# A conditional encoder layer on 8 cores: w_ada contracted on TensorE, first units in two groups of four tiles

## Chip, cores and metric

The kernel runs on one Trainium2 chip with 8 cores. Each core computes one sequence of the batch with the same program; the cores do not exchange data. The time is the device time of the slowest core in microseconds.

## What is computed

One layer for each sequence of 4096 positions and width 1024. In the part that matters here, a vector `c` is turned into a shift and a scale by one third each of `w_ada`, x is normalized with them into h, and h is multiplied by the columns of `w_in`:

```python
c_act = jax.nn.silu(c)
mod = jnp.einsum("bd,de->be", c_act, w_ada[l]) + b_ada[l]
shift, scale, gate = jnp.split(mod, 3, axis=-1)
h = rms_norm(x, norm_g[l]) * (1.0 + scale[:, None, :]) + shift[:, None, :]
z = jnp.einsum("bsd,de->bse", h, w_in[l])
a, a_glu, a_gate, u, v, b_gate = jnp.split(z, SPLITS, axis=-1)
y_a = conv_group(a, a_glu, a_gate, ...)      # a * sigmoid(a_glu), conv of 31, LayerNorm, swish, gate
y_b = gmlp_group(u, v, b_gate, ...)          # spatial gating over chunks of 128 positions
y = jnp.einsum("bse,ed->bsd", jnp.concatenate([y_a, y_b], axis=-1), w_out[l])
x = x + gate[:, None, :] * y                 # and a final RMSNorm
```

## The kernel before

The five engines each run one program, in an order written out by hand; semaphores join them. The sequence has 32 tiles of 128 positions (t). The first phase computes `a * sigmoid(a_glu)` for all tiles and stores it, and stores h transposed; the later phases (v, u and b with the convolution between them, then gates and the output) read both back.

**Units.** `zunits` lists 64 units (t, u): tile t against half u (512 columns) of the two thirds `a` (s = 0) and `a_glu` (s = 1). A unit is 16 matmuls of 128x512 in bf16 into two PSUM banks (`glu_unit`, L665 is the matmul), 8 contraction blocks j for s = 0 and then 8 for s = 1. ScalarE takes tanh of the s = 1 bank (`tanh`, L833), VectorE combines it with the s = 0 bank into `Gt` (`glu`, L989), SP stores it. The order is t = 0 to 7 with u = 0, t = 0 to 7 with u = 1, then from tile 8 both halves of each tile.

**hT.** Two tiles are a half block (hb). ScalarE squares x (`x_sq`, L815), VectorE forms the mean (`x_ms`, L962), POOL raises it to -1/2 (L564), VectorE scales (`x_scale`, L969). TensorE transposes (`transposes`, L651) and VectorE (blocks j 0 to 3, `hT_evac`, L979) and ScalarE (4 to 7, L825) write it to `hT` with the scale `Gs` and the shift `shiftv`. Half blocks 1, 2 and 3 are transposed after units 1, 2 and 4 (`xt_after`).

**Weights of the opening.** `ada` is a ring of six slots of 512 KB. Its loads are numbered n: 0 to 7 are the shift columns of w_ada in eight blocks of 128 rows, 8 to 15 the scale columns, 16 to 31 pieces of w_in (u, s and two blocks j each, `wpiece`). Load n waits on SP until load n-6 has been used (`s_acc`). VectorE multiplies each w_ada piece by its 8th of `cact` and adds it into `acc` (`ada_acc`, L936 for the first, L940); TensorE then sums over the 128 partitions by fp32 matmuls with `acc` as weights and two columns of ones (L744), eight for shift and eight for scale, into the bank `mod`. VectorE forms `shiftv` and `Gs` from it (L1065 to L1068). A w_in piece is cast to bf16 into `wa` by VectorE (`w_cast`, L946), pieces 24 to 31 after units 2, 4, 5 and 6.

**SP's order.** c and vecs, w_ada pieces with x tiles 0 and 1 among the first, all up to n = 23, then x2 to x5, loads 24 and 25, x6, x7, loads 26 to 31; the stores of Gt and hT come behind these.

**PSUM.** `PsumRing` hands out eight banks in the order of the `take` calls; `claim` makes TensorE wait until a bank's last content has been read, `emptied` says by which semaphore.

Of the kernel before, what the change touches and what calls it, by code (L numbers as in the profile page):

```python
# [45 lines left out]
def build_program(D, S):  # L46
# [49 lines left out]
    zunits = [(t, u) for u in range(2) for t in range(8)] + [(t, u) for t in range(8, NTILE) for u in range(2)]  # L96
    zlast = {t: n for n, (t, u) in enumerate(zunits) if u == 1}
    NU = len(zunits)
    xt_after = {1: 1, 2: 2, 3: 4}
    xt_after.update({h: 4 * h - 3 for h in range(4, NHALF)})  # L100
    x_after = {1: 0, 2: 1, 3: 3}
    x_after.update({h: 4 * h - 5 for h in range(4, NHALF)})
    xt_at = {n: h for h, n in xt_after.items()}
    x_at = {n: h for h, n in x_after.items()}
    wcast_at = {2: (24, 26), 4: (26, 28), 5: (28, 30), 6: (30, 32)}
# [20 lines left out]
    P.take(("xt", 0), 2)  # L126
    P.take(("mod",))
# [41 lines left out]
    with contextlib.ExitStack() as st:  # L169
# [33 lines left out]
        cact = put("cact", [128, KD], F32)  # L203
        negh = put("negh", [128, 1], F32)
        ssx = put("ssx", [128, 4], F32)
# [13 lines left out]
        acc = put("acc", [128, 2 * D], F32, WB0 + 24576)  # L219
# [36 lines left out]
        def psb(b):  # L256
# [26 lines left out]
        s_const, s_ident, s_cact, s_acc, s_mod, s_gs, s_taps, s_wsT, s_bm, s_accg, s_gmat, s_fold, s_zero = (  # L283
            sem(n) for n in ("const", "ident", "cact", "ada_acc", "mod_out", "gs", "taps_half", "wsT_made",
# [48 lines left out]
        def wpiece(n):  # L333
            u, r = divmod(n - 2 * KD, KD)
            s, jj = divmod(r, KD // 2)
            return u, s, 2 * jj

        def sync_prog(sp):
# [5 lines left out]
            def load_ada(n):  # L344

                if n >= 6:
                    sp.wait_ge(s_acc, n - 5)
# [228 lines left out]

# [656 lines left out]
```

## Time and profile before

| | us |
|---|---|
| median of 3 runs | 1045.98 |
| lowest, highest | 1045.19, 1068.79 |
| profiled execution, its time | 1047.08 |
| profiled execution, span of core 0, the slowest | 1045.5 |
| spans of the eight cores | 1036.6 to 1045.5 |

The span runs from the first to the last instruction of a core. Busy times of matmuls overlap, because matmuls are pipelined; a row that merges many of them gives the time from the first start to the last end.
### The profile page before, as it was taken

How to read it: one execution, taken by the hardware profiler on the slowest of the kernel's cores; microseconds unless marked ns; L12 is line 12 of the kernel's file. 1: busy time of each engine (PE TensorE's matmuls, PEld its weight loads, DVE VectorE, ACT ScalarE, POOL GpSimd, SP SyncE). 2: the span in 40 equal slices, each digit the busy share in tenths (PEclk: the TensorE clock that was granted, in tenths of full speed). 3: DMA queues.
4: the chain of work that ended last, by engine and by line, in shares of the span. 5: the costliest groups of instructions: out<-in, count | busy, mean ns of one | idle time of the engine just before them, and what ended most of it. 6: DMA issues, size and time to landing. Idle time of an engine off the chain costs nothing.

```text
span 1045.5 us, 17730 instructions; the slowest of 8 cores (1036.6 to 1045.5 us)
## 1 busy us (share of the span) xinstructions
PE 972.5 (93%) x5821; PEld 481.7 (46%) x5928; DVE 552.1 (53%) x1046; ACT 409.7 (39%) x707; POOL 119.7 (11%) x189
## 2 busy tenths in 40 slices
PE   0589999999999989899999999989999999999996
PEld 0334444444445545455555554444444444444442
DVE  4653345444337747466666756653643735437243
ACT  1152444444335526263535442245244252442411
POOL 1010011112100101010100000010211212112011
PEclk9999999999999989999999999989999999999998
DMA  8996789998878879889989654353446344463241
GB/s 264 315 265 181 223 201 211 226 226 195 190 194 252 202 216 223 250 257 218 263 201 275 183 165 108 120 180 143 161 165 220 139 162 164 172 229 122 101 161 80
DMA packets 132416, 204.49 MB, mean 196 GB/s; under 512 B 82230, under 2 KB 90422, under 8 KB 125160
## 3 DMA queue, kind: packets, MB, share of 16 engines
q1 hardware_dynamic: 123368, 178.19, 56.7%
q0 software_dynamic: 8960, 25.17, 10.5%
q8 instruction: 50, 0.82, 0.3%
q14 instruction: 38, 0.31, 0.1%
HBM read 160.99 MB, written 50.74 MB: 203 GB/s over the span
## 4 chain that ended last, share of the span: by engine, by line
PE 83%; DMA 8%; DVE 2%; SPq 2%; issue 2%; ACT 1%; POOL 0%; DVEq 0%; POOLq 0%; ACTq 0%
PE ps L686 27%; PE ps L733 21%; PE ps L665 20%; PE ps L775 9%; DMA sb_T<-taps_scratch 3%; PE ps L678 2%; DMA sb_ada<-w_ada 2%; DMA sb_ada<-w_in 2%; SPq L415 2%; PE ps L713 1%; PE ps L651 1%; PE ps L695 1%; DMA conv_scratch<-sb_Gw 1%; ACT sb_junk L815 0%; DVE sb_cst L1027 0%
## 5 line engine op out<-in xcount | busy, mean ns | idle before, releaser
L665 PE MATMUL ps<-sb_wa,sb_hT 128*128 128x512 bf16 x999 | 225.6, 383 | 7.9 <-DVE sb_wa L946 4.1
L686 PE MATMUL ps<-sb_hT,sb_wb 128*128 128x512 bf16 x992 | 228.9, 383 | 1.7
L665 PEld LDWEIGHTS ps<-sb_wa,sb_hT 128*128 128x128 bf16 x1024 | 100.2, 99 | 127.6 <-issue 13.5
L686 PEld LDWEIGHTS ps<-sb_hT,sb_wb 128*128 128x128 bf16 x1024 | 98.3, 99 | 108.9 <-issue 4.7
L733 PE MATMUL ps<-sb_wout,sb_ybt 128*128 128x512 bf16 x510 | 120.7, 379 | 0.1
L733 PE MATMUL ps<-sb_wout,sb_sga 128*128 128x512 bf16 x490 | 118.7, 379 | 1.2
L686 PE MATMUL ps<-sb_hT,sb_wg 128*128 128x512 bf16 x503 | 113.3, 384 | 0.6 <-issue 0.2
L775 PE MATMUL ps<-sb_wb,sb_hT 128*128 128x512 bf16 x495 | 112.2, 379 | 1.0
L989 DVE SCALAR_TENSOR_TENSOR sb_Gt<-sb_th,ps 128x512 bf16<-128x512 bf16 x64 | 43.9, 686 | 107.2 <-ACT sb_th L833 107.2
L909 ACT ACTIVATE sb_sgb<-ps 128x512 bf16<-128x512 f32 x64 | 38.2, 596 | 147.9 <-PE ps L686 147.9
L843 ACT ACTIVATE sb_Gp<-sb_Gw 128x336 bf16<-128x336 bf16 x128 | 94.2, 776 | 2.8 <-DMA sb_Gw<-glu_scratch 2.8
L859 ACT ACTIVATE sb_junk<-sb_xres 128x1024 bf16<-128x1024 f32 x32 | 33.8, 1057 | 154.6 <-DVE sb_xres L1170 154.6
L833 ACT ACTIVATE sb_th<-ps 128x512 bf16<-128x512 f32 x64 | 38.2, 597 | 140.3 <-PE ps L665 137.4
L1141 DVE TENSOR_TENSOR sb_ub<-ps,sb_sgb 128x512 bf16<-128x512 f32 x64 | 44.2, 691 | 87.0 <-ACT sb_sgb L909 87.0
L686 PEld LDWEIGHTS ps<-sb_hT,sb_wg 128*128 128x128 bf16 x512 | 50.7, 99 | 62.0 <-issue 3.3
L733 PEld LDWEIGHTS ps<-sb_wout,sb_ybt 128*128 128x128 bf16 x512 | 50.1, 98 | 60.4
L733 PEld LDWEIGHTS ps<-sb_wout,sb_sga 128*128 128x128 bf16 x512 | 49.8, 98 | 58.8
L1047 DVE TENSOR_TENSOR sb_sga<-sb_sact,sb_sga 128x2048 bf16<-128x2048 bf16 x16 | 19.5, 1225 | 107.3 <-ACT sb_sact L869 107.3
L775 PEld LDWEIGHTS ps<-sb_wb,sb_hT 128*128 128x128 bf16 x512 | 48.4, 98 | 54.6
L898 ACT ACTIVATE sb_vhat<-ps,sb_vnm,sb_vrs 128x512 bf16<-128x512 f32 x64 | 46.2, 773 | 68.8 <-DVE sb_vnm L1129 68.8
L997 DVE TENSOR_TENSOR sb_Gw<-ps,sb_cb 98x336 bf16<-98x336 f32 x128 | 62.1, 501 | 6.6 <-PE ps L678 6.3
L849 ACT ACTIVATE sb_sga<-ps 128x512 bf16<-128x512 f32 x64 | 38.1, 595 | 64.0 <-PE ps L686 63.9
(70 smaller groups left out, 871.0 us busy)
## 6 DMA issues: line engine op xcount, KB each, us to landing
sb_T<-taps_scratch SPq DMA_DIRECT2D x32, 1024.0 KB, 11.0
sb_xt<-x SPq DMA_DIRECT2D x32, 512.0 KB, 9.2
sb_hT<-hT_scratch SPq DMA_DIRECT2D x16, 1024.0 KB, 8.6
sb_xres<-x SPq DMA_DIRECT2D x32, 512.0 KB, 3.5
out<-sb_xres POOLq DMA_DIRECT2D x32, 512.0 KB, 3.0
sb_Gw<-glu_scratch SPq DMA_DIRECT2D x8, 1344.0 KB, 14.1
conv_scratch<-sb_Gw SPq DMA_DIRECT2D x8, 1029.0 KB
sb_ada<-w_ada SPq DMA_DIRECT2D x16, 512.0 KB, 8.5
```

What stands on the lines that cost most here:

```text
L665: mm = pe.matmul(ps[:, bs[s], :], lhsT=hT[:, (t // 4) % 2, j, (t % 4) * 128:(t % 4) * 128 + 128], rhs=wa[:, s, j, 512 * u:512 * u + 512], ...
L686: mm = pe.matmul(ps[:, b, :], lhsT=w[:, j, c * 128:(c + 1) * 128], rhs=hT[:, n % 2, j, :], start=(j == 0), stop=(j == KD - 1))
L733: mm = pe.matmul(ps[:, bs[n], :], lhsT=lhsT, rhs=wout[:, j, n * 512:(n + 1) * 512], start=(j == 0), stop=(j == 2 * KD - 1))
L775: mm = pe.matmul(ps[:, bs[u], :], lhsT=hT[:, i % 2, j, q * 128:(q + 1) * 128], rhs=wb[:, 1, j, 512 * u:512 * u + 512], start=(j == 0), sto ...
L833: ac.activation(out=th[:, n % 2, :], in_=ps[:, bank(("z", n), 1), :], func=AF.Tanh, scale=0.5).then_inc(s_th, 1)
L843: ac.activation(out=Gp[:, k % NGP, :, :], in_=Gw[:, ch % 2, :, cc:cc + CG].rearrange("p w e -> p e w"), func=AF.Copy).then_inc(s_gp, 1)
L849: ac.activation(out=sga[i % 2][:, c, :], in_=ps[:, bank(("gate", i, c)), :], func=AF.Silu).then_inc(s_sga, 1)
L898: ac.activation(out=vhat[:, q, 512 * u:512 * u + 512], in_=ps[:, bank(("v", i, q), u), :], func=AF.Identity, bias=vnm[:, t % 2:t % 2 + 1], ...
L909: ac.activation(out=sgb[:, c % 2, :], in_=ps[:, bank(("b", i, c)), :], func=AF.Silu).then_inc(s_sgb, 1)
L989: ve.scalar_tensor_tensor(out=Gt[:, n % 8, :], in0=th[:, n % 2, :], scalar=1.0, in1=ps[:, bank(("z", n), 0), :], op0=ALU.add, op1=ALU.mult ...
L997: ve.tensor_tensor(out=Gw[0:WIN, ch % 2, :, cc:cc + CG], in0=ps[0:WIN, bank(("cv", k)), 0:NW * CG].rearrange("p (e w) -> p w e", w=NW), in ...
L1141: ve.tensor_tensor(out=ub[:, c, :], in0=ps[:, bank(("u", i, c)), :], in1=sgb[:, c % 2, :], op=ALU.mult).then_inc(s_ub, 1)
```

## The change

VectorE no longer accumulates w_ada, `acc` and its 16 matmuls go. TensorE contracts each w_ada piece as it comes (`ada_piece`: eight fp32 matmuls, a 128x128 block of the piece as weights, columns j and j+1 of `cact` as the moving operand, added up in the bank `mod`, which a product of ones and zeros clears first). Half blocks 0 and 1 are transposed after pieces 8 and 13, before `mod` is complete. x tiles 0 to 5 are loaded among the pieces. The first eight units are (t 0 to 3, u 0) and (t 0 to 3, u 1), computed as two groups (`glu_group`): for each piece of w_in, in order of arrival and now s = 1 first, all four tiles are multiplied by it, so a group holds eight banks. From tile 4 on both halves of each tile follow one another, s = 1 first. Half block 2 is transposed after the first group, half block 3 after unit 9. The casts 24 to 31 come after units 2 and 3, and `s_acc` is split into `s_ada` (used by TensorE) and `s_wcast`.

```diff
-    zunits = [(t, u) for u in range(2) for t in range(8)] + [(t, u) for t in range(8, NTILE) for u in range(2)]
+    zunits = [(t, u) for u in range(2) for t in range(4)] + [(t, u) for t in range(4, NTILE) for u in range(2)]
...
+    xt_at = {3: 2}
+    xt_at.update({4 * h - 3: h for h in range(3, NHALF)})
+    x_at = {4 * h - 5: h for h in range(3, NHALF)}
...
     P.take(("xt", 0), 2)
+    P.take(("xt", 1), 2)
     P.take(("mod",))
...
-            s, jj = divmod(r, KD // 2)
-            return u, s, 2 * jj
+            half, jj = divmod(r, KD // 2)
+            return u, 1 - half, 2 * jj
...
-                if n >= 6:
-                    sp.wait_ge(s_acc, n - 5)
+                if 6 <= n < 2 * KD + 5:
+                    sp.wait_ge(s_ada, n - 5)
+                elif n == 2 * KD + 5:
+                    sp.wait_ge(*filled(("mod",)))
+                elif n >= 6:
+                    sp.wait_ge(s_wcast, n - 5 - 2 * KD)
...
+            x_behind = {1: 0, 3: 1, 7: 2, 9: 3, 19: 4, 21: 5}
+            for n in range(4 * KD):
                 load_ada(n)
+                if n in x_behind:
+                    load_x(x_behind[n])
             load_x(6)
             load_x(7)
...
+            def ada_piece(n):
+                h, j = divmod(n, KD)
+                b = bank(("mod",))
+                pe.wait_ge(ld_ada[n % 6], 16 * (n // 6 + 1))
+                for e in range(KD):
+                    col = 2 * (h * KD + e)
+                    mm = pe.matmul(ps[:, b, col:col + 2], lhsT=ada[:, n % 6, e * 128:(e + 1) * 128],
+                                   rhs=cact[:, j:j + 2], start=False, stop=(n == 2 * KD - 1 and e == KD - 1))
+                if n == 2 * KD - 1:
+                    mm.then_inc(full[b], 1)
+                else:
+                    mm.then_inc(s_ada, 1)
+
+            def glu_group(first):
+                u = zunits[first][1]
+                for half in range(2):
+                    s = 1 - half
+                    for jj in range(0, KD, 2):
+                        pe.wait_ge(s_wcast, u * KD + half * (KD // 2) + jj // 2 + 1)
+                        for n in range(first, first + 4):
+                            t = zunits[n][0]
+                            if jj == 0:
+                                claim(("z", n), s)
+                            if n < 4 and half == 0 and t % 2 == 0:
+                                if jj < 4:
+                                    pe.wait_ge(s_hTd, 4 * (t // 2) + jj + 2)
+                                else:
+                                    pe.wait_ge(s_hTa, 4 * (t // 2) + jj - 2)
+                            b = bank(("z", n), s)
+                            for j in range(jj, jj + 2):
+                                mm = pe.matmul(ps[:, b, :], lhsT=hT[:, 0, j, t * 128:t * 128 + 128],
+                                               rhs=wa[:, s, j, 512 * u:512 * u + 512], start=(j == 0),
+                                               stop=(j == KD - 1))
+                            if jj == KD - 2:
+                                mm.then_inc(full[b], 1)
...
-            pe.wait_ge(s_ident, 3)
-            transposes(0)
+            pe.wait_ge(s_cact, 1)
+            pe.wait_ge(s_const, 1)
             b, = claim(("mod",))
-            pe.wait_ge(s_const, 1)
-            for e in range(2 * KD):
-                if e % KD == 0:
-                    pe.wait_ge(s_acc, KD + e)
-                mm = pe.matmul(ps[:, b, 2 * e:2 * e + 2], lhsT=acc[:, e * 128:(e + 1) * 128], rhs=ones_f[:, 0:2],
-                               start=True, stop=True)
-            mm.then_inc(full[b], 1)
-
+            pe.matmul(ps[:, b, 0:4 * KD], lhsT=ones_f[:], rhs=nil[:], start=True, stop=False)
+            for n in range(2 * KD):
+                ada_piece(n)
+                if n == 8:
+                    pe.wait_ge(s_ident, 3)
+                    transposes(0)
+                if n == 13:
+                    transposes(1)
             for n in range(NU):
-                glu_unit(n)
+                if n in (0, 4):
+                    glu_group(n)
+                if n >= 8:
+                    glu_unit(n)
                 if n in xt_at:
                     transposes(xt_at[n])
```

On ScalarE and VectorE the order of the opening follows. VectorE now runs, after x_ms and x_scale of tiles 0 to 3 and cast 16:

```diff
             hT_evac(0)
-            for n in range(18, 3 * KD):
+            hT_evac(1)
+            for n in range(17, 20):
                 w_cast(n)
+            x_ms(4)
+            x_scale(4)
+            for n in range(20, 23):
+                w_cast(n)
+            x_ms(5)
+            x_scale(5)
+            w_cast(23)
 
             for n in range(NU):
                 glu(n)
+                if n == 2:
+                    w_cast(24)
+                if n == 3:
+                    w_cast(25)
                 if n in xt_at:
                     hT_evac(xt_at[n])
...
-                for m in range(*wcast_at.get(n, (0, 0))):
-                    w_cast(m)
+                if n == 3:
+                    for m in range(26, 4 * KD):
+                        w_cast(m)
```

ScalarE squares tiles 0 to 3 first, evacuates half blocks 0 and 1, squares tile 4, and squares tile 5 after the tanh of unit 1. On POOL the memsets of `ones_f`, `nil` and the ninth column of `cact` move to the front, and its wait ahead of the first load into `wb` is for the mod bank and 16 casts.

## Rows read from the trace of the kernel before

**Rows 1.** Page, part 1: engine, busy us, share of span, instructions.
```profile
PE 972.5 (93%) x5821; PEld 481.7 (46%) x5928; DVE 552.1 (53%) x1046; ACT 409.7 (39%) x707; POOL 119.7 (11%) x189
```

**Rows 2.** Page, part 4: the chain that ended last, by engine.
```profile
PE 83%; DMA 8%; DVE 2%; SPq 2%; issue 2%; ACT 1%; POOL 0%; DVEq 0%; POOLq 0%; ACTq 0%
```

**Rows 3.** Busy by stretch: PE, PEld, DVE, ACT, POOL; granted clock, DMA share, GB/s.
```profile
20.00:25.00 5.00, 1.61 (x15) 1.41 (x16) 4.45 (x6) 0.00 (x0) 1.59 (x1) 1.00 0.99 354
25.00:30.00 5.00, 3.95 (x20) 3.63 (x18) 4.55 (x5) 0.00 (x0) 0.00 (x0) 1.00 1.00 322
...
75.00:110.00 35.00, 34.79 (x171) 16.38 (x174) 13.67 (x27) 11.22 (x21) 1.58 (x2) 1.00 0.69 197
```

**Rows 4.** Chain in order of time, opening: start, us, what.
```profile
6.30 13.20 DMA sb_ada<-w_ada
```

**Rows 5.** Timeline of VectorE: start, us, what, [idle before <- releaser].
```profile
7.89 0.75 DVE L936 TENSOR_SCALAR sb_acc<-sb_ada,sb_cact 128x1024 f32<-128x1024 f32 x1 [7.89 <-DMA sb_ada<-w_ada]
...
39.08 0.69 DVE L946 TENSOR_SCALAR sb_wa<-sb_ada 128x1024 bf16<-128x1024 f32 x1 [0.95 <-DMA sb_ada<-w_in]
40.86 0.17 DVE L1065 TENSOR_TENSOR sb_shiftv<-ps,sb_vecs 128x8 f32<-128x8 f32 x1 [1.09 <-PE ps L744]
...
41.56 1.36 DVE L979 TENSOR_SCALAR sb_hT<-ps,sb_Gs,sb_shiftv 128x256 bf16<-128x256 bf16 x4 [0.18 <-DVE sb_Gs L1068]
...
52.05 0.69 DVE L989 SCALAR_TENSOR_TENSOR sb_Gt<-sb_th,ps 128x512 bf16<-128x512 bf16 x1 [1.60 <-ACT sb_th L833]
```

**Rows 6.** Timeline of TensorE, core 0, same columns.
```profile
24.40 1.01 PE L651 MATMUL ps<-sb_ident_b,sb_xs 128*128 128x128 bf16 x8 [2.84 <-DVE sb_xs L969]
25.59 3.54 PE L744 MATMUL ps<-sb_ones_f,sb_acc 128*128 128x2 f32 x16 [0.18 <-DVE sb_acc L940]
37.21 3.54 PE L744 MATMUL ps<-sb_ones_f,sb_acc 128*128 128x2 f32 x16 [8.07 <-DVE sb_acc L940]
43.71 0.59 PE L665 MATMUL ps<-sb_wa,sb_hT 128*128 128x512 bf16 x1 [2.96 <-DVE sb_wa L946]
...
50.59 4.04 PE L665 MATMUL ps<-sb_wa,sb_hT 128*128 128x512 bf16 x18 [0.88 <-DVE sb_wa L946]
55.27 0.61 PE L651 MATMUL ps<-sb_ident_b,sb_xs 128*128 128x128 bf16 x8 [0.63 <-DVE sb_xs L969]
...
74.58 31.24 PE L665 MATMUL ps<-sb_wa,sb_hT 128*128 128x512 bf16 x141
105.66 1.06 PE L651 MATMUL ps<-sb_ident_b,sb_xs 128*128 128x128 bf16 x16
106.55 13.76 PE L665 MATMUL ps<-sb_wa,sb_hT 128*128 128x512 bf16 x62
```

**Rows 7.** The instructions of L744, core 0: ns min/median/max.
```profile
L744 PEld LDWEIGHTS ps<-sb_ones_f,sb_acc x32: 286/333/337, 25.6 to 40.3; 128*128 128x128 f32 x32
L744 PE MATMUL ps<-sb_ones_f,sb_acc x32: 342/352/353, 25.6 to 40.4; 128*128 128x2 f32 x32
```

**Rows 8.** Timeline of TensorE, core 7.
```profile
23.47 1.01 PE L651 MATMUL ps<-sb_ident_b,sb_xs 128*128 128x128 bf16 x8 [2.84 <-DVE sb_xs L969]
24.66 3.54 PE L744 MATMUL ps<-sb_ones_f,sb_acc 128*128 128x2 f32 x16 [0.18 <-DVE sb_acc L940]
...
42.82 3.78 PE L665 MATMUL ps<-sb_wa,sb_hT 128*128 128x512 bf16 x10 [2.96 <-DVE sb_wa L946]
```

**Rows 9.** Timeline of ScalarE and POOL, in the opening.
```profile
51.28 0.60 ACT L833 ACTIVATE sb_th<-ps 128x512 bf16<-128x512 f32 x1 [7.82 <-PE ps L665]
51.77 1.05 ACT L815 ACTIVATE sb_junk<-sb_xt 128x1024 bf16<-128x1024 f32 x1
...
54.56 0.97 POOL L564 TENSOR_TENSOR sb_rsx<-sb_rsx,sb_negh 128x1 f32<-128x1 f32 x1 [0.69 <-DVE sb_rsx L962]
```

**Rows 10.** An fp32 weight load later on, L756: ns min/median/max.
```profile
L756 PEld LDWEIGHTS ps<-sb_wsT_f,sb_ones_f x4: 190/190/190, 157.4 to 158.4; 128*128 128x128 f32 x4
```

**Rows 11.** Page, part 6: issues, KB each, us from issue to landing.
```profile
glu_scratch<-sb_Gt SPq DMA_DIRECT2D x64, 128.0 KB, 9.7
```

More of the change, by code:

```diff
@@ L202, in build_program @@
         shiftv = put("shiftv", [128, KD], F32)
-        cact = put("cact", [128, KD], F32)
+        cact = put("cact", [128, KD + 1], F32)
         negh = put("negh", [128, 1], F32)
+        nil = put("nil", [128, 4 * KD], F32)
         ssx = put("ssx", [128, 4], F32)
@@ L461, in sync_prog @@
                     load_x(2 * (n // 4 + 3) + 1)
+                if n == 1:
+                    store_hT(0)
                 if n - 1 in xt_at and xt_at[n - 1] % 2 == 1:
@@ L575, in c_rstd @@
                                  op=ALU.pow).then_inc(s_crs, 1)
+            po.memset(ones_f[:], 1.0)
+            po.memset(nil[:], 0.0)
+            po.memset(cact[:, KD:KD + 1], 0.0).then_inc(s_const, 1)
             po.memset(ident_f[:], 0.0).then_inc(s_ident, 1)
@@ L603, in pool_prog @@
                 if m == 0:
-                    po.wait_ge(s_acc, 4 * KD)
-                    po.wait_ge(s_gs, 2)
+                    po.wait_ge(*filled(("mod",)))
+                    po.wait_ge(s_wcast, 2 * KD)
                 if 0 <= m < 4:
@@ L633, in pe_prog, with claim @@
         def pe_prog(pe):
-            def claim(key):
+            def claim(key, part=None):
                 waited = {}
-                for b, n in P[key]:
-                    if n:
+                for m, (b, n) in enumerate(P[key]):
+                    if n and part in (None, m):
                         s, v = emptied(*P.history[b][n - 1])
@@ L656, in glu_unit @@
             def glu_unit(n):
                 t, u = zunits[n]
-                bs = claim(("z", n))
                 pe.wait_ge(s_hTd, 4 * (t // 2 + 1))
                 pe.wait_ge(s_hTa, 4 * (t // 2 + 1))
-                for s in range(2):
+                for s in (1, 0):
+                    claim(("z", n), s)
+                    b = bank(("z", n), s)
                     for j in range(KD):
-                        if t == 0 and j % 2 == 0:
-                            pe.wait_ge(s_acc, 2 * KD + u * KD + s * (KD // 2) + j // 2 + 1)
-                        mm = pe.matmul(ps[:, bs[s], :],
-                                       lhsT=hT[:, (t // 4) % 2, j, (t % 4) * 128:(t % 4) * 128 + 128],
+                        mm = pe.matmul(ps[:, b, :], lhsT=hT[:, (t // 4) % 2, j, (t % 4) * 128:(t % 4) * 128 + 128],
@@ L873, in act_prog @@
             ac.wait_ge(ld_c, 16)
-            ac.activation(out=cact[:], in_=cact[:], func=AF.Silu).then_inc(s_cact, 1)
-            for t in range(2):
+            ac.activation(out=cact[:, 0:KD], in_=cact[:, 0:KD], func=AF.Silu).then_inc(s_cact, 1)
+            for t in range(4):
                 x_sq(t)
@@ L1047, in gated @@
                 ve.tensor_tensor(out=dst, in0=sact[:, hb % 2, :, :], in1=dst, op=ALU.mult).then_inc(s_ya, 1)
-            for n in range(4):
-                ada_acc(n)
-            x_ms(0)
-            ada_acc(4)
-            x_scale(0)
-            ada_acc(5)
-            x_ms(1)
-            ada_acc(6)
-            x_scale(1)
-            for n in range(7, 2 * KD):
-                ada_acc(n)
+            for t in range(4):
+                x_ms(t)
+                x_scale(t)
             w_cast(16)
-            w_cast(17)
             ve.wait_ge(ld_vecs, 16)
```

56 lines of the change are left out of this document (12 added, 44 removed).

## The prediction, made before the changed kernel was timed

> **What bounds the kernel now.** I read the page's busy shares first: TensorE is busy for 93% of the span [rows 1], and the chain that ended last is made of TensorE for 83% and of transfers for 8% [rows 2]. So nearly everything after the opening is matmul after matmul, and what is worth looking for is where TensorE still stands idle. The table by stretches shows it: from 20 to 30 us the DMA engines are full (0.99 to 1.00, 322 to 354 GB/s) while TensorE is busy for 5.56 of 10 us and stands for the rest; from 75 us on TensorE is busy for 34.79 of 35 us [rows 3]. The chain in order of time says the same of the opening: it is a string of weight transfers, the first 13.2 us long [rows 4]. A microsecond won or lost before about 75 us therefore reaches the end of the span one for one, because the following phases wait for that phase's own products (stores of Gt, loads of hT) and not for a fixed time.
>
> Next I dated the opening. On VectorE [rows 5] the first w_ada piece is used at 7.89, and w_in piece 17 is cast at 39.08, straight behind its transfer; both waited for DMA. From piece 0 to piece 17 nineteen further transfers landed (17 pieces, 2 x tiles) in 39.08 - 7.89 = 31.2 us, so 1.64 us each: that is the pace of DMA here. On TensorE [rows 6] the second half of the mod product starts at 37.21 and ends 3.54 later, at 40.75. I call that moment M. The first GLU matmul is at 43.71.
>
> How much is then lost until TensorE runs without a break? Units 5 to 13 run from 74.58 to 105.66 [rows 6]: nine units in 31.08, 3.453 us a unit. The transposes of a half block take 106.55 - 105.66 = 0.89. Had everything run at this pace, 14 units and three transposes before 105.66 would have started at 105.66 - 48.34 - 2.67 = 54.65. So before loses 54.65 - 40.75 = 13.9 us between M and steady work: matmuls at the low clock, waits for casts, waits for x tiles 2 to 7 that were loaded behind the weights.
>
> **The change, part by part.**
>
> First part: the contraction of w_ada moves from 16 operations of VectorE and 16 fp32 products of TensorE to 16 x 8 = 128 fp32 products of TensorE. Each has exactly the form of the old ones: a 128x128 fp32 weight load against 2 columns. The old line left two records for each product; eight products (16 records) take 3.54 us, twice, with loads of 333 ns and matmuls of 352 ns [rows 6, 7]. The matmul hardly streams anything, so the weight load sets the spacing: (3.54 - 0.352)/15 = 0.2125 us a record. One piece is 16 records: 3.40 us if pieces follow each other without a seam, 3.54 if each starts afresh. A piece arrives every 1.64 us, so TensorE, and no longer DMA, is the bound of this stretch. Sixteen pieces take 54.5 to 56.6 us; I take 55.2, near the lower end, since the next piece is already in SBUF and its wait is met when TensorE reaches it. Inside the stretch lie the transposes of half blocks 0 and 1, which are at the low clock here too: eight take 1.01 [rows 6], sixteen back to back about 1.8, two pairs 3.6. The ones-times-nil product ahead of it fits before the first piece lands. The new M is 7.9 + 55.2 + 3.6 = 66.7, against 40.75: **26.0 us later**. Bounds 25.2 and 27.5.
>
> The price hangs on the clock. The matmul's granted clock reads 1.00 in this stretch [rows 3] and so does not tell the level; the pace does. Transposes of 128 columns take 1.01 for eight early and 0.61 later [rows 6]: the lower level (1.2 GHz) first, the upper (2.4 GHz) later. All fp32 products of the old line were at the lower one: their shortest matmul is 342 ns against a median of 352, and core 7 shows what matters most [rows 7, 8]. There transposes from 23.47 and fp32 products from 24.66 to 28.20, 4.7 us with hardly a gap, never rose; but the ten bf16 matmuls from 42.82 took 3.78, where ten at the low spacing (0.427 each, last one 0.59) would take 4.43. So those rose some 3 us after their start. I read this as: fp32 loads with 2 columns behind them do not lift the clock, a stream of 512-column matmuls does. The Trainium skill, "TensorE: Matmul & The Clock Gate", section "Part 1: The HAM clock gate", says that the clock is held down by default and that sustained activity of TensorE releases it; by that rule 55 us of unbroken work would soon run at the upper level, and it is the second case below. The same page's section "LDWEIGHTS (loading the stationary operand)" prices a load by its columns alone, 128/1.2 = 107 ns; by it a piece would be an estimated 1.7 us and M would hardly move, but the measured spacing here is 0.2125, and the measurement decides.
>
> What the 19.5 us of VectorE work removed are worth: nothing. It waited for transfers in that stretch, and now waits for TensorE instead.
>
> While TensorE lags, the six slots of `ada` stay full, so DMA idles. Load n waits for piece n-6 to be used: at M pieces 16 to 20 are in or landing, x0 to x4 too; load 21 waits for the mod bank, 22 and later for casts. Behind them on SP's queue wait x5, x6, x7 and the stores of Gt. The stores begin around M + 20; unit 8 needs the first slot of Gt at about M + 36, so this is covered; were it not, the stores' landing (9.7 us [rows 11]) would show as a wait at unit 8.
>
> Second part: the groups. After M, VectorE needs 40.86 to 41.56 and a bit for Gs and shiftv, 0.8 in all, then 1.36 for its four evacuations [rows 5]. A first-piece product needs two of them: TensorE starts at M + 1.6. The start is at the low clock; bf16 rose after 3 to 5 us in rows 6 and 8 (ten matmuls at 0.427 or so after 43.71, on core 0, 18 in 4.04 at the upper level from 50.59), which loses half of it, 2.0. Eight pieces of eight matmuls are 4 x 3.453 = 13.8. Group 0 ends at M + 17.4. Its casts: 17 to 19 follow both evacuations (M + 3.5) at 0.69 [rows 5], in time for TensorE at M + 5. Cast 23 stands behind x_scale(5), which stands behind tanh(1), a square and the pow (0.60, 1.05 and about 1 [rows 9], then 0.75): M + 14.2, needed at M + 15.7, so hidden. Cast 24 stands behind glu(2): VectorE and ScalarE alternate glu and tanh (0.69 and 0.60 [rows 5, 9]) from the end of unit 0 at M + 16.1, cast 24 is done at M + 19.0. TensorE has its transposes of half block 2 (0.9, to M + 18.3) as cover, and stands for 0.8. Group 1 runs from M + 19.1 to M + 32.9; transfers 24 to 31 land before it needs them.
>
> In before's measure that is 8 units (27.6) and transposes 1 and 2 (1.8) done by M + 32.9, a start of steady work at M + 3.5. Before it was M + 13.9. **Second part: 10.4 us won.** Bounds: at best no loss at all but the 1.6 less the early transposes (13.2 won); at worst both groups wait as often as the old units, and 5 are won.
>
> Other edits (memsets put ahead on POOL, the reversed order of the halves, the later units in pairs from tile 4 on, POOL's wait on the cast counter) lie beside running matmuls: units of 3.453 us cover a tanh and a glu of 1.29. Without that cover they would cost up to 1.3 us once.
>
> **Sum.** +26.0 - 10.4 = +15.6 us. The span of the profiled execution, 1045.5, becomes 1061.1; its time of 1047.1 lies 1.1 above the median of the runs, 1046.0, so the median becomes 1061.6. I write 1061.5.
>
> **The rivals.**
> *A, the forecast, 74%:* fp32 products stay at the lower level. With the bounds of both parts (+25.2 - 13.2 and +27.5 - 8 as a likely worst) it holds 1058 to 1066.
>
> *B, 13%, faster:* the clock rises during the contraction and stays up. For it speaks only that no fp32 stretch in the trace lasted more than 3.54 us; against it, core 7. A 128-column fp32 load of 190 ns stands at the upper level [rows 10], against 333. A piece is then between 3.40/2 = 1.70 and 3.40 x 190/333 = 1.94 us, close to the 1.64 of DMA plus the gaps that x tiles leave. Twenty transfers land by 7.9 + 19 x 1.64 = 39.1, M is about 41, and the rest is bound by transfers: piece 31 is the 38th, 68.6, so group 1 ends near 73.4 and steady work counts from 73.4 - 27.6 - 1.8 = 44.0: 10.6 won, a time of 1035. It decides if the clock rises before the seventh piece (each piece at the upper level wins 1.5 to 1.7; ten of them undo the loss). It is the outcome that the rule of the Trainium skill on sustained activity, above, would give.
>
> *C, 13%, slower by over 2%:* M moves as in A, but the groups win nothing. The place is group 0: only five weight pieces are on the chip at M, all further loads and casts pass through one ring and one VectorE order with evacuations, x_scale and glu between. If TensorE stands between pieces, bf16 matmuls stay at 0.427, and a group takes 64 x 0.427 = 27.3 instead of 13.8. One group so adds 13.5, of which 2.0 are counted: 11.5 more, 1073. It decides from some 5.5 us of extra waits on, where 1061.5 becomes 1067.
>
> **How the numbers follow.** About 2% (21 us) is what a measurement of this kernel can tell from no change. A and B both lie within it; A's upper edge (6%) and C (13%) lie above it; below it lies almost nothing, since even B's 1035 is 1.0%. So faster 0.01, same 0.80, slower 0.19. The range takes A whole, most of C below 1070, and the low side down to 1053, where the clock rises late; left out are B and C's tail.
>
> **What would show each step.** In the changed profile: TensorE unbroken from about 8 to 67 us with 16 records a piece in 3.4 us and matmuls of about 352 ns (right), or about half of it after some us (B); DMA engines well under 0.9 in 20:60; the first GLU matmul near 68; 64 matmuls of group 0 in about 16 us and a wait of under 1 us ahead of group 1; steady units from there. I am wrong if M lies near 41, if the fp32 spacing changes, or if the groups show waits for `sb_wa` of several us.

## The result, and the profile after

| | us |
|---|---|
| ratio of the changed kernel to before | 1.0159 (95% interval 1.0139 to 1.0179) |
| 1.0159 x 1045.98 | 1062.6 |
| predicted | 1061.5 (1053 to 1070) |
| span of the profiled execution, slowest core | 1060.7 (before 1045.5) |

The changed kernel is slower by 1.6%, some 16.6 us. (On both kernels some executions run one die at a lower granted clock and take over 20 us more; the ratio leaves those out.)

The page of the changed kernel, its first line and parts 1 and 4. What answers to them are [rows 1, 2]:

```profile
span 1060.7 us, 18252 instructions; the slowest of 8 cores (1053.9 to 1060.7 us)
...
PE 1026.0 (97%) x6154; PEld 530.2 (50%) x6154; DVE 532.9 (50%) x1030; ACT 408.0 (38%) x707; POOL 109.9 (10%) x191
...
PE 89%; DMA 5%; DVE 2%; SPq 2%; issue 1%; ACT 1%; POOL 0%; DVEq 0%; POOLq 0%; ACTq 0%
```

TensorE is busier than before, 97% against 93%, and the kernel is slower. Busy time is no measure of progress: of the new 53 us some 49 lie in the opening, where TensorE was busy for 9.1 us before and is busy for 58.0 now. The timeline of TensorE on the slowest core, 7 (start, us, what), is the row set that decides the case; before it are [rows 6]:

```profile
7.58 30.85 PE L656 MATMUL ps<-sb_cact,sb_ada 128*128 128x2 f32 x144 [2.50 <-DMA sb_ada<-w_ada]
38.30 1.87 PE L645 MATMUL ps<-sb_ident_b,sb_xs 128*128 128x128 bf16 x16
39.96 17.17 PE L656 MATMUL ps<-sb_cact,sb_ada 128*128 128x2 f32 x80
56.99 1.87 PE L645 MATMUL ps<-sb_ident_b,sb_xs 128*128 128x128 bf16 x16
58.65 6.93 PE L656 MATMUL ps<-sb_cact,sb_ada 128*128 128x2 f32 x32
67.26 1.01 PE L680 MATMUL ps<-sb_wa,sb_hT 128*128 128x512 bf16 x2 [1.68 <-DVE sb_hT L1001]
68.44 1.01 PE L680 MATMUL ps<-sb_wa,sb_hT 128*128 128x512 bf16 x2 [0.16 <-ACT sb_hT L856]
70.37 16.06 PE L680 MATMUL ps<-sb_wa,sb_hT 128*128 128x512 bf16 x60 [0.92 <-ACT sb_hT L856]
86.29 1.05 PE L645 MATMUL ps<-sb_ident_b,sb_xs 128*128 128x128 bf16 x16
88.39 13.97 PE L680 MATMUL ps<-sb_wa,sb_hT 128*128 128x512 bf16 x64 [1.05 <-DVE sb_wa L968]
102.20 7.07 PE L694 MATMUL ps<-sb_wa,sb_hT 128*128 128x512 bf16 x32
```

From 7.58 to 65.58 TensorE has not one gap that the trace shows, 256 fp32 records, and mod is complete at M = 65.58. Nine pieces (144 records) take 30.85, so (30.85 - 0.352)/143 = 0.2133 us a record, 3.41 a piece. The forms of all 256 on that core (ns min/median/max), against [rows 7]:

```profile
L656 PEld LDWEIGHTS ps<-sb_cact,sb_ada x256: 289/333/337, 7.6 to 65.2; 128*128 128x128 f32 x128
L656 PE MATMUL ps<-sb_cact,sb_ada x256: 319/352/353, 7.6 to 65.2; 128*128 128x2 f32 x128
```

Same durations as the 32 of the old line: the lower level throughout. While TensorE works, the DMA engines run dry once the slots and the x tiles are in (stretch: busy of PE, PEld, DVE, ACT, POOL, granted clock, DMA share, GB/s):

```profile
8.00:20.00 12.00, 12.00 (x58) 12.00 (x58) 1.81 (x4) 2.30 (x4) 1.11 (x2) 1.00 1.00 323
20.00:30.00 10.00, 10.00 (x49) 10.00 (x49) 0.91 (x2) 2.22 (x4) 0.55 (x1) 1.00 0.95 313
30.00:40.00 10.00, 10.00 (x57) 10.00 (x57) 0.91 (x2) 0.08 (x1) 0.55 (x1) 1.00 0.52 155
40.00:50.00 10.00, 10.00 (x50) 10.00 (x48) 0.00 (x0) 0.00 (x0) 0.00 (x0) 1.00 0.47 145
50.00:60.00 10.00, 10.00 (x57) 10.00 (x57) 0.69 (x1) 0.00 (x0) 0.00 (x0) 1.00 0.40 121
```

Before, core 0, they were full there:

```profile
40.00:50.00 10.00, 6.25 (x17) 2.44 (x18) 5.30 (x13) 1.93 (x4) 0.00 (x0) 1.00 1.00 307
50.00:60.00 10.00, 5.95 (x36) 2.90 (x37) 4.86 (x11) 6.14 (x12) 1.51 (x2) 0.94 0.98 307
```

The granted clock of the changed kernel reads 1.00 in all five stretches, at matmuls that run at the 1.2 GHz level. It is the pace that tells the level.

**Where the 16.6 us are.** Over the eight cores, M has its median at 65.2 (64.8 to 65.9), before 40.3: +24.9. Group 1 ends 35.5 after M (35.1 to 36.6). Its 8 units (27.6) and the transposes of two half blocks (1.8), taken off at the steady pace, put the start of steady work at 65.2 + 35.5 - 29.4 = 71.3, that is M + 6.1. Before, it was 54.7, that is M + 14.4. So, counted from M, the second part won 14.4 - 6.1 = 8.3, and 24.9 - 8.3 = 16.6. The last GLU unit now ends at 309.3 in the median of the cores, before at 292.6: 16.7 later, all of the difference and nothing after it.

### The profile page after: what moved, and what is told of

The parts are those of the page before. It is cut to its first block, busy times and chain, and to the rows that moved or that the text cites. A ratio compares the mean times of both kernels' runs of the same rounds, so it can differ in the third digit from the quotient of the medians.

```text
span 1060.7 us, 18252 instructions; the slowest of 8 cores (1053.9 to 1060.7 us)
## 1 busy us (share of the span) xinstructions
PE 1026.0 (97%) x6154; PEld 530.2 (50%) x6154; DVE 532.9 (50%) x1030; ACT 408.0 (38%) x707; POOL 109.9 (10%) x191
## 4 chain that ended last, share of the span: by engine, by line
PE 89%; DMA 5%; DVE 2%; SPq 2%; issue 1%; ACT 1%; POOL 0%; DVEq 0%; POOLq 0%; ACTq 0%
PE ps L714 27%; PE ps L761 21%; PE ps L694 18%; PE ps L806 8%; PE ps L656 5%; DMA sb_T<-taps_scratch 3%; PE ps L680 3%; PE ps L706 2%; SPq L416 2%; PE ps L645 1%; PE ps L741 1%; PE ps L723 1%; DMA conv_scratch<-sb_Gw 1%; DMA sb_ada<-w_ada 1%; DVE sb_cst L1049 0%
## 5 line engine op out<-in xcount | busy, mean ns | idle before, releaser
L714 PE MATMUL ps<-sb_hT,sb_wb 128*128 128x512 bf16 x1024 | 235.6, 384 | 0.0
L694 PE MATMUL ps<-sb_wa,sb_hT 128*128 128x512 bf16 x896 | 196.0, 379 | 0.0
L694 PEld LDWEIGHTS ps<-sb_wa,sb_hT 128*128 128x128 bf16 x896 | 87.1, 98 | 103.3 <-issue 1.1
L761 PE MATMUL ps<-sb_wout,sb_sga 128*128 128x512 bf16 x512 | 120.9, 379 | 0.0
L806 PE MATMUL ps<-sb_wb,sb_hT 128*128 128x512 bf16 x512 | 114.7, 379 | 0.1
```

Of the source, the lines that this page charges most:

```text
L694: mm = pe.matmul(ps[:, b, :], lhsT=hT[:, (t // 4) % 2, j, (t % 4) * 128:(t % 4) * 128 + 128], rhs=wa[:, s, j, 512 * u:512 * u + 512], star ...
L714: mm = pe.matmul(ps[:, b, :], lhsT=w[:, j, c * 128:(c + 1) * 128], rhs=hT[:, n % 2, j, :], start=(j == 0), stop=(j == KD - 1))
L761: mm = pe.matmul(ps[:, bs[n], :], lhsT=lhsT, rhs=wout[:, j, n * 512:(n + 1) * 512], start=(j == 0), stop=(j == 2 * KD - 1))
L806: mm = pe.matmul(ps[:, bs[u], :], lhsT=hT[:, i % 2, j, q * 128:(q + 1) * 128], rhs=wb[:, 1, j, 512 * u:512 * u + 512], start=(j == 0), sto ...
```

## The experiments

### The two parts, one at a time

**e_groups** undoes the contraction and keeps the groups.

```diff
-                    mm = pe.matmul(ps[:, b, col:col + 2], lhsT=ada[:, n % 6, e * 128:(e + 1) * 128],
-                                   rhs=cact[:, j:j + 2], start=False, ...)
+                    mm = pe.matmul(ps[:, b, 2 * e:2 * e + 2], lhsT=acc[:, e * 128:(e + 1) * 128],
+                                   rhs=ones_f[:, 0:2], start=True, stop=True)   # after 8 and 16 ada_acc of VectorE
```

> The changed kernel with its first part undone: VectorE accumulates the w_ada pieces again and TensorE only sums over the partitions (16 fp32 products), everything else as changed (x tiles among the pieces, half blocks 0 and 1 transposed early, two groups of four tiles). M is the moment at which mod is complete. Theory: the loss of the change is TensorE's fp32 contraction alone. Then M is bound by transfers again: 20 transfers to 39.1, the last accumulation 1.3, eight products 3.5, so M = 44; the second group ends 35.5 after M as in the changed kernel (79.5), steady work counts from 79.5 - 29.4 = 50.1 against 54.7 before: 4.6 won, about 1041.4, ratio 0.996. Rival (the groups are what costs, waits for casts inside them): M the same, but ratio 1.00 or above. A second rival: group 1 becomes bound by transfers, piece 31 landing at 68.6 or later; then the second group ends after 80 and the ratio is 0.997 to 1.00.

Measured: 0.996 (0.9947 to 0.9974), faster than before. M is 44.86 on the slowest core and group 1 ends 35.0 later:

```profile
41.32 3.54 PE L653 MATMUL ps<-sb_ones_f,sb_acc 128*128 128x2 f32 x16 [1.57 <-DVE sb_acc L967]
...
66.08 13.97 PE L675 MATMUL ps<-sb_wa,sb_hT 128*128 128x512 bf16 x64 [1.05 <-DVE sb_wa L973]
79.89 7.07 PE L689 MATMUL ps<-sb_wa,sb_hT 128*128 128x512 bf16 x32
```

The groups cost nothing; they win some 4.2 us in all. That is less than the 8.3 counted from M above, and the medians of the cores show why: M is at 44.6 here, 4.4 later than before (two more x tiles are now loaded ahead of the last w_ada pieces), and group 1 ends at M + 35.7, which puts steady work at M + 6.3. So 8.1 are won after M and 4.4 given up ahead of it.

**e_contract** is the kernel before with the contraction alone (`ada_piece` in place of `ada_acc` and of the 16 products with `acc`; units, loads and casts in the old order).

> The kernel before with only the first part of the change: w_ada pieces contracted on TensorE as they arrive (the ones-times-nil product, 128 fp32 products, half block 0 transposed after piece 8), order of units, loads and casts as before. Theory: the two parts add. M = 7.5 + 54.5 + 1.7 = 63.7 against 40.3 before (median of the cores), and the 14.5 us lost after M before stay nearly as they are: +23.4 us, 1069.4, ratio 1.022. Rival (the parts interact: with the loads of x tiles no longer behind an idle queue, the waits after M shrink by themselves and the groups won little): ratio 1.016 or below, as the changed kernel.

Measured: 1.0205 (1.0187 to 1.0223); M = 63.60 on the slowest core. The 1.022 of the theory lies in the interval, the 1.016 of the rival does not. The product of the two, 1.0205 x 0.996 = 1.0164, is the changed kernel's 1.0159 within the intervals. So the parts add, as far as the intervals of some 2 us can tell, and the loss is the contraction's.

### Why the contraction is slow: the form of the product

**e_bf16** has VectorE cast each piece to bf16 and multiplies in bf16 (the conditioning is rounded more coarsely, and a slot of `ada` is now free after the cast instead of after TensorE's use).

```diff
+                ve.tensor_scalar(out=adb[:, n % 8, :], in0=ada[:, n % 6, :], scalar1=1.0, ...)
-                    mm = pe.matmul(..., lhsT=ada[:, n % 6, e * 128:(e + 1) * 128], rhs=cact[:, j:j + 2], ...)
+                    mm = pe.matmul(..., lhsT=adb[:, n % 8, e * 128:(e + 1) * 128], rhs=cactb[:, j:j + 2], ...)
```

> The changed kernel, but VectorE casts each w_ada piece to bf16 (one operation of 0.7 us, eight slots) and TensorE contracts it with bf16 weights and a bf16 silu(c): 128 products in bf16 instead of fp32, so the conditioning is rounded more coarsely. Theory (the bound is the spacing of fp32 weight loads, 2 x 0.213 us a product): a bf16 product needs one load at about 0.107 at the low clock, a piece 0.9 us, below the 1.64 of its transfer; M = 39.1 + 0.7 + 1.1 = 40.9, steady work from M + 6.1 = 47.0: 7.7 won against before, 1038.3, ratio 0.993. Rival (the cost is one of the products themselves, their number or the waits at each piece, not of fp32): a piece still takes over 1.7 us and TensorE stays busy to past 45; ratio above 0.997.

Measured: 0.9928 (0.9911 to 0.9946), as the theory said. The mechanism was larger than I priced it. The timelines of its weight loads and of its matmuls on core 3, the slowest, and one operation of VectorE:

```profile
10.21 0.30 PEld L656 LDWEIGHTS ps<-sb_cactb,sb_adb 128*128 128x128 bf16 x8 [1.57 <-issue]
```
```profile
10.24 0.35 PE L656 MATMUL ps<-sb_cactb,sb_adb 128*128 128x2 bf16 x8 [1.51 <-DVE sb_adb L972]
...
26.85 1.86 PE L645 MATMUL ps<-sb_ident_b,sb_xs 128*128 128x128 bf16 x16
...
39.24 0.35 PE L656 MATMUL ps<-sb_cactb,sb_adb 128*128 128x2 bf16 x8 [0.40 <-DVE sb_adb L972]
42.76 1.01 PE L680 MATMUL ps<-sb_wa,sb_hT 128*128 128x512 bf16 x2 [3.17 <-DVE sb_hT L1011]
```
```profile
40.58 0.69 DVE L978 TENSOR_SCALAR sb_wa<-sb_ada 128x1024 bf16<-128x1024 f32 x1 [1.49 <-DMA sb_ada<-w_in]
```

A piece takes 0.35 us, not the 0.9 that I expected, against 3.41 in fp32: ten times less for the same 128 columns and at the same low level (16 transposes between the pieces take 1.86, as in the changed kernel). The Trainium skill, "TensorE: Matmul & The Clock Gate", section "Weight-path perf modes — Fast Weight Load (FWL) and DoubleRow", says that a weight of 128 columns that is not fp32 is loaded over four paths at once, fp32 gaining nothing; these rows agree in direction. M is 39.6. From M on 1.5 us more are lost than in the changed kernel (3.17 until the first GLU matmul, not 1.68): the cast of w_in piece 16 waits for its transfer and stands on VectorE ahead of `shiftv` and `Gs`. Group 1 ends at M + 37.3 in the median of the cores.

**e_moving** keeps fp32 and exchanges the operands: one column of `cact` is the weight and the piece streams.

```diff
+                for m in range(2):
+                    mm = pe.matmul(ps[0:1, ROWB[h][m], :], lhsT=cact[:, j:j + 1],
+                                   rhs=ada[:, n % 6, 512 * m:512 * m + 512], start=(j == 0), stop=(j == KD - 1))
+    # then ScalarE and VectorE copy the row, and 16 products lhsT=rowt[0:1, 128 columns], rhs=ones_f[0:1, 0:2]
```

> The changed kernel with the operands of the contraction exchanged: a column of cact (128x1) is the weight, the fp32 piece of w_ada streams as 2 x 512 columns and adds up in one row of PSUM; ScalarE and VectorE copy the row to SBUF, and 16 fp32 products of one row turn it into the columns of mod. Same fp32 arithmetic, still on TensorE. Theory: the loss came from 128-column fp32 loads with next to nothing streamed behind them, at the low clock. Streaming costs 4 records of 0.43 a piece at the upper level (four such records took 1.88 in the kernel before), 1.72 us against a transfer of 1.64, and it is the kind of work that lifts the clock: M = 39.1 + 1.7 + 0.9 for the copies + 1.9 for eight products = 43.6, steady work about 6 later, 49.5, 5.2 won against before, ratio 0.995. Rival (fp32 in any form leaves the clock down): 3.4 us a piece, M = 7.5 + 54.5 + 3.5 + 4.5 = 70, ratio 1.020.

It gave a trace but no ratio, so I repeated it as **e_moving_b**:

> The kernel with the operands of the contraction exchanged, once more, since only one undisturbed time of it is there (1041.8, against 1042.1 to 1045.8 of the kernel before beside it). Its opening agreed with the theory (four records a piece in 1.88 us from the second or fourth piece on, M at 44.8), so the ratio expected stays 0.995 to 0.998; the rival (fp32 leaves the clock down, 1.020) is refuted by those rows.

Measured there: 0.9969 (0.9958 to 0.9981), with M at 45.4 on the slowest core, 6. TensorE in its opening:

```profile
7.05 9.07 PE L656 MATMUL ps<-sb_ada,sb_cact 128*1 128x512 f32 x16 [7.05 <-DMA sb_ada<-w_ada]
17.65 7.03 PE L656 MATMUL ps<-sb_ada,sb_cact 128*1 128x512 f32 x16 [1.52 <-DMA sb_ada<-w_ada]
...
37.25 5.31 PE L656 MATMUL ps<-sb_ada,sb_cact 128*1 128x512 f32 x12
43.49 1.91 PE L667 MATMUL ps<-sb_ones_f,sb_rowt 1*128 1x2 f32 x16 [0.94 <-DVE sb_rowt L1093]
```

The first four pieces take 9.07, the next four 7.03, 1.76 each: with fp32 streamed the clock rose within the first pieces and stayed up, and DMA stays busy (share 0.99 and 0.98 in 20:30 and 30:40, where the changed kernel has 0.95 and 0.52). So neither fp32 nor TensorE is the fault, but fp32 as the 128-column weight.

### The clock

**e_fill2** and **e_fill4** put two and four bf16 matmuls of 512 columns, whose results nobody uses, ahead of each fp32 piece.

```diff
+                for _ in range(2):          # 4 in e_fill4
+                    pe.matmul(ps[:, 7, :], lhsT=ident_b[:], rhs=th[:, 0, :], start=True, stop=True)
                 for e in range(KD):
```

> The changed kernel with two more bf16 matmuls of 512 columns ahead of each of the 16 pieces (ident_b times a constant tile, into a PSUM bank that is cleared before it is used; they compute nothing that is needed). Theory: fp32 loads with 2 columns do not lift TensorE's clock, 512-column matmuls do; if two in a piece are enough, the pieces after the first few take 16 x 0.107 + 2 x 0.216 = 2.15 us, M = 7.5 + 2 x 4.3 + 14 x 2.15 + 1.9 = 48, and group 0 starts at the upper level: steady work from about 52, ratio 0.997. Then more work is less time. Rival 1 (two are not enough, or fp32 loads hold the clock down): a piece takes 3.4 + 0.85 = 4.25, M = 7.5 + 68 + 3.5 = 79, ratio 1.029. Rival 2 (the spacing of fp32 loads does not depend on the clock, 0.2125 is their own): a piece takes 3.4 + 0.43, M = 72, ratio 1.022.

Measured: 1.0242 (1.022 to 1.0264), between rivals 1 and 2, and the trace says which. Four of eight cores never rose during the contraction, three did in the middle of it, and one in its last two pieces. Core 7:

```profile
44.50 1.87 PE L646 MATMUL ps<-sb_ident_b,sb_xs 128*128 128x128 bf16 x16
46.16 1.06 PE L658 MATMUL ps<-sb_th,sb_ident_b 128*128 128x512 bf16 x2
47.02 2.01 PE L661 MATMUL ps<-sb_cact,sb_ada 128*128 128x2 f32 x16
48.88 0.59 PE L658 MATMUL ps<-sb_th,sb_ident_b 128*128 128x512 bf16 x2
49.31 2.08 PE L661 MATMUL ps<-sb_cact,sb_ada 128*128 128x2 f32 x16
51.26 1.01 PE L658 MATMUL ps<-sb_th,sb_ident_b 128*128 128x512 bf16 x2
52.06 3.41 PE L661 MATMUL ps<-sb_cact,sb_ada 128*128 128x2 f32 x16
```

and one piece of core 1:

```profile
71.01 1.84 PE L661 MATMUL ps<-sb_cact,sb_ada 128*128 128x2 f32 x16
```

On core 7 the clock rises after transposes and extra matmuls in one stretch (on four cores neither of the two such stretches did that); a piece of fp32 products then takes 2.0 us, and 1.84 on core 1, which refutes rival 2 (their spacing does depend on the clock); and at 51.26 it is down again, although TensorE has not stood still. So the fp32 loads with 2 columns, with two matmuls of 512 between, did not hold the clock up either. Elsewhere a piece takes 4.08 with its two extra matmuls, which is rival 1.

> As the run with two extra bf16 matmuls in each piece, with four: 0.86 us more work in a piece at the upper level, 1.71 at the lower. In the run with two, four of eight cores rose for two pieces, just after the dense stretch of transposes and extra matmuls, ran a piece's products in 1.84 to 2.28 us instead of 3.41, and fell again while fp32 products ran. Theory: what lifts the clock and keeps it up is the share of 512-column matmuls; if four in a piece (1.7 of 5.0 us) are enough, pieces take 1.86 + 0.86 = 2.7, M = about 7.5 + 3 x 5.0 + 13 x 2.7 + 1.9 = 60, and group 0 starts at the upper level: steady work from 64, ratio 1.009. If they are not enough, a piece takes 5.0, M = 7.5 + 80 + 3.5 = 91, steady work from 97, ratio 1.040. Rival (a single rise keeps the clock up whatever follows): refuted already by the run with two, nothing between the two numbers would revive it.

There is no ratio for this one; the one time that can be set beside the kernel before is 1079.2 us against 1044.9 to 1046.8, some 3.2% more. The trace of the opening is clear: a piece takes 4.93 us and M is 89.90 on core 5,

```profile
84.83 1.87 PE L658 MATMUL ps<-sb_th,sb_ident_b 128*128 128x512 bf16 x4
86.49 3.41 PE L661 MATMUL ps<-sb_cact,sb_ada 128*128 128x2 f32 x16
```

with rises for a piece or two on other cores (core 4: products in 2.23 and 2.25, then 3.41 again); M is 85.0 to 89.9 over the eight. The theory's hopeful half (four are enough, M at 60) fell; its other half (91) was near.

### The part after M

Predicted were 10.4 us won, measured 8.3. On core 7 the loads of group 0 show two causes. First the low level lasts to 76.30, 18 matmuls at 0.427 (loads every 0.43 until then, of 0.15 us each), where I had counted 2.0 us lost, some nine matmuls:

```profile
...
70.34 0.14 PEld L680 LDWEIGHTS ps<-sb_wa,sb_hT 128*128 128x128 bf16 x2 [1.79 <-issue]
...
75.87 0.15 PEld L680 LDWEIGHTS ps<-sb_wa,sb_hT 128*128 128x128 bf16 x1 [0.28 <-issue]
76.30 9.63 PEld L680 LDWEIGHTS ps<-sb_wa,sb_hT 128*128 128x128 bf16 x45 [0.28 <-issue]
```

Second there is the wait of 0.92 for ScalarE's `hT` at 70.37, which I had not seen: tile 2's bank for s = 1 is the one from which ScalarE evacuates half block 1.

**e_order** takes that wait and the one of 1.05 ahead of group 1 away.

```diff
+        def zb(n, s):                      # units 0 to 3: the halves change banks
+            return 1 - s if n < 4 else s
...
             w_cast(23)
+            w_cast(24)
...
-                if n == 2:
-                    w_cast(24)
```

> The changed kernel (fp32 contraction as it is) with the two waits of its groups taken away by order: in units 0 to 3 the halves s = 0 and s = 1 change banks, so that tile 2's first matmul waits for VectorE's evacuation of half block 1 (done about 1 us earlier) and not for ScalarE's; and cast 24 stands behind cast 23, ahead of glu(0). In the bf16 variants the transfers of pieces 20 to 23 come just in time and hide what is won in group 0; here, with M 25 us later, they are long in. Theory: the 0.92 us at tile 2 / piece 17 and the 1.05 ahead of group 1 are on the path, group 1 ends 1.5 to 2.0 earlier after M than in the changed kernel (35.5, median of the cores), at 33.5 to 34; ratio 1.014. Rival (something else is late at the same moments: cast 17, which VectorE can do only after its eight evacuations, or glu(0), which the transposes of half block 2 wait for): under 0.7 us won, 34.8 or more.

Measured: 1.0132 (1.0115 to 1.0148), an interval that still touches that of the changed kernel (1.0139 to 1.0179). The profiles tell them apart: group 1 ends 33.5 after M (median of the cores, 33.1 to 34.0) instead of 35.5 (35.1 to 36.6). Core 1:

```profile
67.41 1.86 PE L683 MATMUL ps<-sb_wa,sb_hT 128*128 128x512 bf16 x4 [1.68 <-DVE sb_hT L1004]
69.42 14.69 PE L683 MATMUL ps<-sb_wa,sb_hT 128*128 128x512 bf16 x60 [0.15 <-issue]
83.95 1.06 PE L648 MATMUL ps<-sb_ident_b,sb_xs 128*128 128x128 bf16 x16
84.84 1.71 PE L683 MATMUL ps<-sb_wa,sb_hT 128*128 128x512 bf16 x6
87.18 12.68 PE L683 MATMUL ps<-sb_wa,sb_hT 128*128 128x512 bf16 x58 [0.62 <-ACT sb_hT L859]
```

The 2.0 are not the sum of the two waits. The wait at tile 2 was on the path: the row of 60 matmuls starts at M + 3.70 instead of M + 4.78 in the median of the cores, 1.1 won. The row itself takes 14.0 instead of 14.8, 0.75 won; it has no break in either kernel, so this is less time at the low level. The wait ahead of group 1 is gone, but a new one of 0.62 has come behind it (tile 7's bank waits for ScalarE's evacuation of half block 2), and from the transposes of half block 2 to the end of group 1 it takes 15.75 instead of 15.91: 0.16 won.

**e_ready, e_swap, e_steady** try the same on the bf16 variant, where M is 25 us earlier. e_ready puts extra matmuls behind pieces 8 to 15 (three each, five behind the last); e_swap adds the other bank order, for all units, and cast 24 ahead of glu(0); e_steady has 11 behind the last piece and five in each of the two breaks of group 0.

```diff
+                for _ in range(3 if 8 <= n < 2 * KD - 1 else 5 if n == 2 * KD - 1 else 0):   # 11 in e_steady
+                    pe.matmul(ps[:, 7, :], lhsT=ident_b[:], rhs=th[:, 0, :], start=True, stop=True)
...
+                            if n == 2 and half == 0 and jj in (0, 2):                         # e_steady only
+                                idle(5)
```

> The variant with the bf16 contraction, plus extra bf16 matmuls of 512 columns that compute nothing needed, put where TensorE waits anyway: three behind each piece from 8 to 14 and five behind piece 15, while the evacuations run. Theory: of what the groups lose after M (6.1 us to steady work in the changed kernel, 3.5 predicted), the larger part is that group 0 starts at the low clock; with the clock up at M the 18 or so matmuls at 0.427 vanish: 3 us won against the bf16 variant, ratio 0.990. Rival 1 (the extra work delays the last pieces and the start of group 0, 1.28 us at the low clock behind each piece that comes every 1.64): M 1 to 2 later, ratio 0.993 or above. Rival 2 (the breaks of the first matmuls of group 0, waits for the evacuations, let the clock fall again): group 0 still has its matmuls at 0.427, ratio 0.993.

> The variant of the run beside it, with two waits of the groups taken away by order: the s = 1 half of a unit uses the bank of the pair that VectorE empties first (the banks of the two halves change places), so that tile 2 need not wait for ScalarE's evacuation of half block 1; and cast 24 stands ahead of glu(0) instead of behind glu(2). Theory: the break of 0.92 us in group 0 and that of 1.05 ahead of group 1, seen in the changed kernel, are on the path; 1.5 to 1.9 more won, ratio 0.988. Rival (they are hidden by what is late next: the evacuation's own end on VectorE, glu(0) delayed by the cast): ratio as the run beside it, 0.990.

> The bf16 variant with extra matmuls where TensorE waits, carried through the breaks: 11 instead of 5 behind piece 15, and five more ahead of tile 2 and again ahead of w_in piece 17 in group 0. Open so far: the part after M won 8.4 instead of 10.4, and in the variant beside it the clock was up at M but fell again in the breaks of 2 to 3 and twice 0.9 us at the start of group 0. Theory: without idle stretches the clock stays up, all 64 matmuls of group 0 run at 0.216; group 0 ends at M + 17.6 instead of M + 20.8, 3 us won against the bf16 variant (0.993): ratio 0.990, and the row of 60 matmuls of group 0 takes 13.1 us instead of 14.5 to 16. Rival (the low stretch in group 0 comes from the many cores that start dense work together, not from idle time): still matmuls at 0.427 in group 0, ratio 0.993.

Measured, in this order: 0.991 (0.9886 to 0.9934), 0.9911 (0.9886 to 0.9935) and 0.9923 (0.9903 to 0.9942), none apart from the 0.9928 of e_bf16. In e_ready the clock was up at M and down again within the first matmuls of group 0, its rival 2; the row of 60 matmuls still took 15.2 to 15.7 us on cores 0, 1 and 5. In e_swap group 1 ends at M + 37.6, as in e_ready (medians): the same reordering as in e_order, and nothing won. In e_steady the clock stays up on cores 0, 1 and 5: on core 5 all 64 matmuls of group 0 stand in rows at 0.22. Group 1 ends at M + 36.5 instead of the M + 37.3 of e_bf16 (medians), 0.8 of the 3 us hoped for, and the time does not tell the two apart. TensorE and VectorE on core 5, two views:

```profile
48.39 9.92 PE L687 MATMUL ps<-sb_wa,sb_hT 128*128 128x512 bf16 x44
58.64 1.89 PE L687 MATMUL ps<-sb_wa,sb_hT 128*128 128x512 bf16 x8 [0.33 <-DVE sb_wa L989]
```
```profile
55.59 0.69 DVE L989 TENSOR_SCALAR sb_wa<-sb_ada 128x1024 bf16<-128x1024 f32 x1 [2.96 <-DMA sb_ada<-w_in]
...
57.14 0.75 DVE L1012 TENSOR_SCALAR sb_xs<-sb_xt,sb_rsx 128x1024 bf16<-128x1024 f32 x1 [0.80 <-POOL sb_rsx L558]
57.81 0.69 DVE L989 TENSOR_SCALAR sb_wa<-sb_ada 128x1024 bf16<-128x1024 f32 x1
```

Piece 22 is cast at 55.59 after 2.96 us of waiting for its transfer, and piece 23 at 57.81 behind x_scale(5). With M at 40 the transfers are what is late next, whatever TensorE does before. The theory of the clock was right as a mechanism and worth next to nothing in this variant; in the changed kernel, with M at 65, no wait for a piece breaks the row of 60, and there the low level is paid for. That price alone was not tried there: what is shown is the 18 matmuls on core 7.

Fastest of all are the bf16 variants, 0.7% to 0.9% under the kernel before. With the arithmetic of the kernel before the best is e_groups, 0.4% under it.

## Why the prediction was right, and where its steps were off

- **The bound moves from DMA to TensorE.** Right: 3.41 us a piece (3.40 to 3.54 predicted), the matmuls' 352 ns, DMA shares of 0.52, 0.47 and 0.40 from 30 to 60 us, the first GLU matmul at 67.3 (near 68). One sign was off: from 20 to 30 us the DMA share was still 0.95, where it was to be well under 0.9 from 20 on.
- **M later by 26.0.** Measured 24.9, just under the lower bound of 25.2. I took 55.2 for the sixteen pieces; they took 54.7, almost without a seam; the first piece was there at 7.2 in the median of the cores, not at 7.9 (core 0's value), and the two pairs of transposes took 3.3 instead of 3.6.
- **No rise of the clock (A against B).** Right; 128 products (256 records) over 58 us stayed at the lower level, and in e_moving_b, where the pieces were streamed, the clock rose within the first four. The Trainium skill, "TensorE: Matmul & The Clock Gate", section "Part 1: The HAM clock gate", says that sustained activity of TensorE releases the clock: e_moving_b agrees, with 1.76 us a piece from the fifth on, and the changed kernel does not, with 3.41 a piece to the last. By the price that the same page of the Trainium skill gives in its section "LDWEIGHTS (loading the stationary operand)", by columns alone, M would have stayed; the measured 0.2133 a record decided.
- **Second part 10.4 won.** Measured 8.3. The step that failed is "ends at M + 32.9"; it was M + 35.5. Mis-sized were the loss at the low level (2.0 counted; 18 matmuls x 0.21 = 3.8 on core 7, some 2.7 in the median of the cores), the breaks at the start of group 0 (0.16 and 0.92, not counted) and the one ahead of group 1 (1.05 for 0.8). As an account of what the groups are worth it was further off: e_groups puts that at 4.2 us, because M itself moves.
- **Rival C** (groups win nothing because of casts and the ring) did not occur; e_groups excludes it. What it describes, TensorE waiting for pieces, shows inside group 0 only in variants with an early M (0.85 and 0.33 on core 3 of e_swap).
- **Rival B's price** can now be read nearly: a piece at the upper level takes 1.84 (core 1 of e_fill2), between its 1.70 and 1.94. In e_bf16, with M at a median of 39.3, the ratio is 0.9928, 1038 us, where I had worked out 1035 with M at 41: group 1 ends at 76.6, not at 73.4.
- The two errors, 1.1 too much in M and 2.1 too much won by the groups, partly cancelled: +15.6 predicted, +16.6 measured. That it is only 1.0 off is luck in part; either error alone would have stayed in the range.

## What to carry to other kernels

Before work is moved to TensorE "because it is idle there", multiply the number of weight loads by their measured spacing and compare with the pace of the transfers: an fp32 weight of 128 columns with 2 columns behind it cost 0.43 us for each product at the low level, ten times a bf16 one, while the same fp32 data streamed as 512 columns nearly kept pace with DMA (1.76 us a piece against 1.64). When two edits travel together, run each alone; here one lost 2.05% and the other won 0.4%, and the sum hid the winner. And a stall that is removed is worth only the distance to what is late next: the same reordering brought the end of group 1 forward by 2.0 us with M at 65 and by nothing with M at 39, and of its two waits only the first paid, since another stood right behind the second.

## What I had not expected of the hardware

- Eight bf16 weight loads of 128 columns with 2 columns behind each took 0.30 us together (10.21 in e_bf16), in an opening whose transposes ran at the pace of the 1.2 GHz level (16 in 1.86); the sixteen fp32 ones of eight products took 3.4.
- The clock fell while TensorE was unbroken at work on fp32 products with two 512-column matmuls ahead of each piece (core 7 of e_fill2, from 2.08 to 3.41 us a piece).
- fp32 products cost 1.84 us a piece on core 1 of e_fill2 at the upper level, against 3.41 at the lower (the 2.01 and 2.08 of core 7 lie at its rise and its fall). From these rows an estimate: even had the clock been up, TensorE would have been a little slower than the 1.64 of a transfer.
